# An encoder step on one core: the order of scaling, sums and statistics in each layer's closing normalisation

## The edit

In the closing normalisation, VectorE's step t did the scaling of tile t-1 and then sums and statistics of tile t; now it does the sums and statistics first. On GpSimd the root of tile t now precedes the offset of tile t-1; in the first normalisation of each layer the order stays. The tail handled by VectorE's offset shrinks from two tiles to one, so GpSimd offsets tile 7 as well. The split of a transposed tile (the low part, layer 0 only) stays last in each step.

```diff
-        ln2 = Norm(nc, c, tag, room, "ln2", D, aps["ln2_g"][layer:layer + 1], aps["ln2_b"][layer:layer + 1], tail=2)
+        ln2 = Norm(nc, c, tag, room, "ln2", D, aps["ln2_g"][layer:layer + 1], aps["ln2_b"][layer:layer + 1], tail=1)
...
         @block.gpsimd
         def _(pool):
-            for ln in (ln1, ln2):
-                for t in range(NT + 1):
-                    if 1 <= t <= ln.pool_tiles:
-                        ln.offset(pool, A[:, t - 1], t - 1)
-                    if t < NT:
-                        ln.rsqrt(pool, mhalf, t)
+            for t in range(NT + 1):
+                if 1 <= t <= ln1.pool_tiles:
+                    ln1.offset(pool, A[:, t - 1], t - 1)
+                if t < NT:
+                    ln1.rsqrt(pool, mhalf, t)
+            for t in range(NT + 1):
+                if t < NT:
+                    ln2.rsqrt(pool, mhalf, t)
+                if 1 <= t <= ln2.pool_tiles:
+                    ln2.offset(pool, A[:, t - 1], t - 1)
...
             for t in range(NT + LAG):
-                if 1 <= t <= NT:
-                    ln2.scale(dve, A[:, t - 1], t - 1)
-                    if t > ln2.pool_tiles:
-                        ln2.offset(dve, A[:, t - 1], t - 1)
                 if t < NT:
                     add_y(dve, N_FC - 2, 2 * t)
                     add_y(dve, N_FC - 2, 2 * t + 1)
                     dve.wait_ge(y_read, G2 * (N_FC - 2) + 2 * t + 2)
                     ln2.statistics(dve, A[:, t], t)
+                if 1 <= t <= NT:
+                    ln2.scale(dve, A[:, t - 1], t - 1)
+                    if t > ln2.pool_tiles:
+                        ln2.offset(dve, A[:, t - 1], t - 1)
                 if layer == 0 and t >= LAG:
                     for n in (2 * (t - LAG), 2 * (t - LAG) + 1):
                         turn2.low(dve, n, x2_freed)
```

## What the kernel has to compute

```python
def layer_norm(x, g, b):
    xf = x.astype(jnp.float32)
    mu = xf.mean(-1, keepdims=True)
    var = jnp.square(xf - mu).mean(-1, keepdims=True)
    return ((xf - mu) * lax.rsqrt(var + LN_EPS) * g + b).astype(x.dtype)

def sq_relu_mlp(x, w1, w2):
    return jnp.square(jax.nn.relu(x @ w1)) @ w2
...
        x = layer_norm(ALPHA * x + y, ln1_g[layer], ln1_b[layer])
        x = layer_norm(ALPHA * x + sq_relu_mlp(x, ff_w1[layer], ff_w2[layer]), ln2_g[layer], ln2_b[layer])
```

## Baseline

| what | value |
|---|---|
| median time of 3 runs | 2787.55 us |
| span of the profiled execution | 2790.9 us |
| TensorE matmul busy | 2646.1 us (95%) |
| VectorE busy | 1546.9 us (55%) |
| ScalarE busy | 922.8 us (33%) |
| GpSimd busy | 175.6 us (6%) |
| last product pass of layer 1 to the end of the span | 2721.84 to 2790.9 us |

### One profiled run, no edit

How to read it: one execution, slowest core, us unless ns; L and a number is a source line. 1 busy time by engine, 2 the same in 40 slices (tenths; PEclk the granted TensorE clock), 3 DMA queues, 4 the chain that set the end, 5 groups by cost and what they waited for, 6 DMA issues and landing times. The chain is left out here.

```text
span 2790.9 us, 36346 instructions
## 1 busy us (share of the span) xinstructions
PE 2646.1 (95%) x14198; PEld 2323.7 (83%) x14198; DVE 1546.9 (55%) x2793; ACT 922.8 (33%) x1762; POOL 175.6 (6%) x168
## 2 busy tenths in 40 slices
PE   7999999999999999979969988899999999999996
PEld 6778789989899999868757777887898999999895
DVE  2445363444444444566889799963634444444535
ACT  3207343323222222322044555562532222223231
POOL 0300040000000000300020000000400000000003
PEclk9999999999999999989965898899999999999998
DMA  4110311101010101131100000003110101011011
GB/s 136 46 41 1 115 49 45 61 30 60 30 60 30 60 30 45 61 94 31 44 8 1 1 1 1 1 30 121 59 46 31 60 30 59 31 42 48 30 46 65
DMA packets 81279, 124.25 MB, mean 45 GB/s; under 512 B 6224, under 2 KB 54736, under 8 KB 81168
## 3 DMA queue, kind: packets, MB, share of 16 engines
q1 hardware_dynamic: 81168, 122.74, 13.4%
HBM read 110.98 MB, written 11.75 MB: 44 GB/s over the span
## 5 line engine op out<-in xcount | busy, mean ns | idle before, releaser
L1213 PE MATMUL psum<-xt_hi,layer_w_hi 128*128 128x384 f32 (+1 forms) x1536 | 505.5, 329 | 3.2 <-DVE xt_lo L847 3.2
L1215 PE MATMUL psum<-xt_hi,layer_w_lo 128*128 128x384 f32 (+1 forms) x1536 | 505.0, 329 | 0.0
L1214 PE MATMUL psum<-xt_lo,layer_w_hi 128*128 128x384 f32 (+1 forms) x1536 | 504.9, 329 | 0.0
L1128 DVE TENSOR_TENSOR act<-psum,act 128x512 f32<-128x512 f32 x540 | 366.2, 689 | 233.6 <-PE psum L1251 230.7
L1249 PE MATMUL psum<-layer_w_hi,layer_h_split 128*128 128x512 f32 x1024 | 400.0, 391 | 2.8 <-DVE layer_h_split L1116 1.6
L1250 PE MATMUL psum<-layer_w_lo,layer_h_split 128*128 128x512 f32 x1024 | 399.3, 390 | 0.0
L1251 PE MATMUL psum<-layer_w_hi,layer_h_split 128*128 128x512 f32 x1024 | 399.1, 390 | 0.0
L1116 DVE TENSOR_TENSOR layer_h_split<-layer_h_raw,layer_h_split 128x384 fp32r<-128x384 f32 (+1 forms) x192 | 98.4, 512 | 352.8 <-ACT layer_h_split L1029 352.8
L1213 PEld LDWEIGHTS psum<-xt_hi,layer_w_hi 128*128 128x128 f32 x1536 | 288.3, 188 | 4.7 <-DVE xt_lo L847 3.5
L1214 PEld LDWEIGHTS psum<-xt_lo,layer_w_hi 128*128 128x128 f32 x1536 | 288.4, 188 | 1.3
L1215 PEld LDWEIGHTS psum<-xt_hi,layer_w_lo 128*128 128x128 f32 x1536 | 288.4, 188 | 0.0
(11 more groups left out here) (215 smaller groups left out, 4067.5 us busy)
## 6 DMA issues: line engine op xcount, KB each, us to landing
layer_w_raw<-in_ff_w SPq DMA_DIRECT2D x64, 1024.0 KB, 6.3
ab_in_w_raw<-in_ab_w_in SPq DMA_DIRECT2D x12, 512.0 KB, 4.5
c_in_w_raw<-in_c_w_in SPq DMA_DIRECT2D x12, 512.0 KB, 3.9
ab_in_xt_raw<-in_xT SPq DMA_DIRECT2D x8, 512.0 KB, 4.2
layer_resid<-in_x SPq DMA_DIRECT2D x16, 256.0 KB, 2.8
x_scratch<-act SPq DMA_DIRECT2D x8, 512.0 KB, 2.6
layer_resid<-x_scratch SPq DMA_DIRECT2D x16, 256.0 KB, 2.7
out_y_prompt<-act SPq DMA_DIRECT2D x8, 512.0 KB, 2.6
```

The costliest lines, as they stand in the source:

```text
L1128: dve.tensor_tensor(acc, banks[4 + g % 4][0:r], acc, ALU.add).then_inc(y_read, 1)
L1213: pe.matmul(out, w1_hi[:, k, w], xt_hi[:, k, a:b], start=(k == 0), stop=False)
L1214: pe.matmul(out, w1_hi[:, k, w], xt_lo[:, k, a:b], start=False, stop=False)
L1215: mm = pe.matmul(out, w1_lo[:, k, w], xt_hi[:, k, a:b], start=False, stop=(k == KT - 1))
```

## Expected

The prediction took VectorE to bound layer 1's closing loop, at 6.48 us a tile against TensorE's 5.57. It summed 2787.55 - 9.8 (layer 1) - 0.9 (layer 0) to 2777.0 us, range 2774.5 to 2779.5.

## On the chip

Run time stayed within half a per cent, down by 0.25%.

The changed kernel takes 2781.37 us, the median of 12 runs (2778.71 to 2788.46), against 2787.14 us for the kernel before (12 runs, 2786.01 to 2792.37). The ratio is 0.9975 with a 95% interval of 0.9966 to 0.9984: 0.25% faster, 4.5 to 9.5 us. The runs of the changed kernel spread over 9.8 us, more than the effect. The profiled execution was one of its longer ones, span 2786.1 us, so the two profiles are compared stretch by stretch and not by their ends.

What follows compares the result with a forecast made beforehand.

Steps and rivals of the forecast that it cites:

- Main cause: Layer 1's closing loop: VectorE bounds it, with 2.30 us idle per turn before the scaling of the tile before.
- ring: Layer 1's closing loop: statistics, GpSimd's root and shift, ScalarE's 1.24, scaling, sums; 6.48 us a tile against TensorE's 5.57.
- the last chain: End of layer 1: scaling tile 7 hides the root, then normalisation, scaling and offset of tile 8, ending near 2777.9 us.
- Layer 1's sum: Layer 1's closing stretch: the end moves from 2787.66 to near 2777.9 us, 9.8 us less.
- "off the path": End of layer 1: GpSimd's 2.40 us offset of tile 7 ends at 2776.8 us and delays nothing.
- the waits: Layer 0's transposes: late offsets make TensorE lose about 1.1 us once and 0.4 in later turns.
- about 1 us of net gain: End of layer 0: VectorE's shorter last chain gives back some 2.5 us, so the next block starts about 1 us sooner.
- the forecast's terms: Layer 0: an offset ends 2.44 + 1.24 + 0.14 + 2.40, about 6.3 us, after the tile's last sum begins.
- The objection that the forecast named: Layer 0: 1.1 us stalls at seven transposes, another 2 us at the last, cancel layer 1's gain: 2787.5 us.
- The two mis-sized terms: The forecast's two deductions: 9.8 us for layer 1's closing stretch and 0.9 us for layer 0.

## Looking back

### Why the prediction missed its range though the main mechanism was right

The prediction was 2777.0 us (2774.5 to 2779.5), a gain of 10.7 us over two closing normalisations; measured were 2781.37 us and a gain of 5.8 by the medians, 4.5 to 9.5 by the interval.

**Main cause, right.** The forecast said that VectorE bounds layer 1's closing loop. In each tile's turn VectorE waited 2.30 us for ScalarE's normalisation of the previous tile before it went on to the next sums. That closed a ring of statistics, root, normalisation, scaling and sums of 6.48 us a tile, while TensorE needs 5.57. With sums and statistics first, the turn is TensorE's 5.57 us. Layer 1's closing stretch, from the start of the last product pass to the end, went from 69.1 to 60.8 us in the profiles. Of the 8.3 us, seven shorter turns gave 6.5 (the root of tile 7 starts 45.3 us after the pass and not 51.7), and 3.7 came as tile 8's sums no longer wait for tile 7's normalisation, scaling and offset (its root starts at 51.0 and not 61.1 us); the last chain behind it took 1.8 back. With the new order in layer 1 alone the kernel took 2781.84 us against 2789.76 for the kernel before beside it; in layer 0 alone 2790.73, no gain. With the new order but the offset of tile 7 left on VectorE it took 2780.04 against 2789.55; with only that offset moved and the old order, 2790.41. So the order in layer 1 is what makes the kernel faster, and the move of the offset is not. How much of it is VectorE's new order and how much GpSimd's, no run separates.

**Layer 1's sum, wrong by 1.5 us.** The sum took 9.8 us off this stretch; 8.3 came. The failed step is the pricing of the last chain: the root at 0.55 us, hidden by the scaling of tile 7, and the last scaling at 1.22 us, though both now run beside the other engine's work. Root and scaling now start within 0.2 us of each other, and the root takes 1.46 us; the last scaling runs beside GpSimd's offset of tile 7 and takes 2.08 us. That is 0.9 + 0.86 = 1.8 us in the last chain, of which the slightly earlier variance of tile 8 gave 0.25 back. With VectorE made to wait for root and shift, and tile 7's offset on VectorE, both were back at 0.54 and 1.21 us. The price could have been read beforehand: in the kernel before, at 1952.64 us, the root takes 1.46 us beside a VectorE weight split of 1.22 us. The Trainium skill, on its page "SBUF — State Buffer", section "Who interferes with whom", states that a VectorE instruction with two inputs in SBUF contends with a GpSimd instruction that reads SBUF. The same page of the Trainium skill, section "SBUF: two separate sides", states that whichever of the two starts first gets the shared pair of ports for its whole instruction. The traces agree: the root ends 0.40 us after the scaling beside it has ended (2772.06 and 2771.66), the last scaling 1.1 us after the offset (2781.55 and 2780.47), so each did most of its work only then. A sum with one input from PSUM did not slow the root: that of tile 0 takes 0.55 us with such a sum beside it (from 2731.90 us).

**GpSimd's offset of tile 7 "off the path", wrong.** The forecast let GpSimd do this 2.40 us offset at no cost. It ends before VectorE's last operation, as forecast, but it holds the last scaling back by 0.86 us. Leaving it on VectorE shortens the stretch by 0.2 us (60.6 against 60.8), not the 0.8 expected, as then the offset on VectorE stretches GpSimd's shift from 0.26 to 0.88 us.

**Layer 0, the waits near, by a sum that doesn't give them, and their balance wrong.** Forecast were a wait of 1.1 us for the first late offset and 0.4 later, and about 1 us of net gain. The waits were 1.23, 0.35 and 0.35 us. That the first came so near is partly luck: the forecast's terms add up to 6.2 us, and they count from the last sum of the next tile, not of the tile itself. Taken so, the first offset ends at 1151.1 us where TensorE wants the tile at 1150.26, a wait of 0.9. They let GpSimd's offset start 0.14 us after the scaling; it started 0.73 us after (1150.82 and 1150.09), as GpSimd first finished the next tile's root and shift. The next block was to start about 1 us sooner; its first product came 0.1 us sooner, and the stretch is only 0.1 to 0.2 us shorter (67.9 to 67.7), because the shorter last chain pays the same two collisions there.

Up to layer 1's mixer the profiles then gain another 2 us (273.3 to 271.2 us), in a stretch where TensorE's clock was 0.84 before and 0.88 after. With only the offset of tile 7 moved and the old order it is even more (270.1 us), so the order isn't needed for it, and with the new order in layer 0 alone the timed runs show no gain (ratio 1.0006, 0.9994 to 1.0019). Its cause stays open. The objection that the forecast named, offsets so late that layer 0 loses all, was real in kind: with every scaling held back another 1.0 us that stretch grew to 70.8 us.

**The range, too narrow for the runs.** It spanned 5 us, when three runs of the kernel before were known that lay within 2.5 us. The changed kernel's 12 runs spread over 9.8 us, and 34 more of the kernel before over 17 us (2784.69 to 2801.74). Within a kernel the time goes with TensorE's mean granted clock: 2778.71 us at 0.957, 2788.46 us at 0.951. Between the profiles, most of them of different kernels, the largest difference lies in layer 1's mixer, whose instructions no edit touches: 465 to 482 us, with a mean granted clock of 0.81 of full speed at 467 us and 0.75 at 482.

**What is left of the miss.** The two mis-sized terms take the forecast gain from 10.7 to 8.3 + 0.1 = 8.4 us, which alone would still have been in the range. The medians show 5.8, with 8.4 inside the measured interval. A second set of 12 runs of the changed kernel has 6.2 us by the medians; an estimate for it at equal mean clock, corrected for the end of the program where TensorE is idle, gives 8.9 us. So the missing 2.6 us fit the clock in stretches that the change doesn't edit. Whether that is chance, or a cost of the new order that arises outside its own stretches, stays open.

### What to carry to other kernels

When an engine's loop waits for a round trip through other engines, do the next tile's independent work first; the gain is the difference between the ring's turn and the next bound, times the turns, and what the last tile no longer waits for. Then price the operations that newly run side by side as a pair, from a row where the same pair already meets: here VectorE with both inputs in SBUF beside GpSimd hardly overlapped, and it cost time in the last chain, where nothing hides it. Judge a change of a few microseconds by its own stretch of several profiles, as a stretch that isn't touched can move the whole by more.

### What the runs showed that I had not expected

- A GpSimd operation on one element per partition takes 0.55 us alone and 1.46 us when VectorE's 1.22 us scaling started 0.16 us before it; its shift goes from 0.26 to 0.88 us beside VectorE's offset.
- TensorE's waits before the transposes of tiles 0 to 5 in layer 0 alternate: 1.23, 0, 0.35, 0, 0.35, 0 us. A wait delays the next product, and so the next offset is in time.
- The mixer's matmuls, 2623 records of them and the same in every kernel, took 399 us of busy time in one profile and 426 in another, with a mean granted clock of 0.81 and 0.75.
